# ScalarE's order of exponentials and transposed-probability copies in a two-branch attention kernel

### What is the reference?

```python
s = (jnp.einsum('bqhn,bshn->bhqs', q_nope, k_nope)
     + jnp.einsum('bqhr,bsr->bhqs', q_rope, k_rope)).astype(jnp.float32) * MLA_SCALE
s = jnp.where(chunk_visible(qpos, kpos), s, -jnp.inf)
p = jax.nn.softmax(s, axis=-1).astype(v.dtype)          # dense branch, 8 heads
o = jnp.einsum('bhqs,bshv->bqhv', p, v)
...
idx_score = jnp.einsum('bqh,bqhs->bqs', wi, jax.nn.relu(score)).astype(jnp.float32)
vals, idx = lax.top_k(idx_score, topk)                  # sparse branch, 8 heads
logits = jnp.einsum('bqgrd,bqkgd->bqgrk', q, kg).astype(jnp.float32) * DSA_SCALE
p = jax.nn.softmax(logits, axis=-1).astype(vg.dtype)    # with a relative-position bias
o = jnp.einsum('bqgrk,bqkgd->bqgrd', p, vg)
...
ya = (oa * jax.nn.silu(ga)) @ w_oa
yb = (ob * jax.nn.silu(gb)) @ w_ob
m = jax.nn.sigmoid(ma) * ya + jax.nn.sigmoid(mb) * yb
return x + gate[:, None] * (m @ w_out)
```

### What was edited?

In each pass of ScalarE's loop over units, the old order is both copies of unit `u - 1`, then both exponentials of unit `u`. The new order alternates: first exponential of `u`, first copy of `u - 1`, second exponential of `u`, second copy of `u - 1`. No instruction is added or removed, and the programs of the other engines stay as they are.

```diff
@@ -1343,10 +1343,11 @@
                 for u in range(NU + 1):
                     if u == NU:
                         output_hi(gate_a, 0, range(2), 1, s_gahi)
-                    for s in units[u - 1] if u else ():
-                        turn_out(s)
-                    for s in units[u] if u < NU else ():
-                        exp(s)
+                    for n in range(2):
+                        if u < NU and n < len(units[u]):
+                            exp(units[u][n])
+                        if u and n < len(units[u - 1]):
+                            turn_out(units[u - 1][n])
                     if u == NU - 1:
                         act.wait_ge(s_oev, uses - 1)
                         output_hi(gate_a, 0, range(4), 0, s_gahi)
```

### What did one profiled run look like?

How to read it: one execution, slowest core, us unless ns; L and a number is a source line. 1 busy time by engine, 2 the same in 40 slices (tenths; PEclk the granted TensorE clock), 3 DMA queues, 4 the chain that set the end, 5 groups by cost and what they waited for, 6 DMA issues and landing times.

```text
span 1103.3 us, 20161 instructions
## 1 busy us (share of the span) xinstructions
PE 1048.9 (95%) x7804; PEld 930.1 (84%) x7804; DVE 742.0 (67%) x1528; ACT 486.4 (44%) x1084; POOL 369.8 (34%) x216
## 2 busy tenths in 40 slices
PE   6999999999999999999989999999999999999995
PEld 4797889788789889899969888887888888879994
DVE  4638996866688776756672699957565432695656
ACT  4535664424444444413253557543344443451322
POOL 1433573331212233143344338342221222223330
PEclk9999998999999999899999999989999999999998
DMA  9554123102144444325414112221112211442422
GB/s 364 220 169 138 57 72 106 40 26 71 40 149 138 158 154 140 101 86 178 136 59 151 59 59 66 62 88 39 59 43 87 69 58 58 134 135 77 148 69 81
DMA packets 33774, 114.27 MB, mean 104 GB/s; under 512 B 4616, under 2 KB 5352, under 8 KB 31760
## 3 DMA queue, kind: packets, MB, share of 16 engines
q1 hardware_dynamic: 32352, 110.47, 30.1%
q10 hardware_dynamic: 1328, 2.53, 0.6%
HBM read 105.86 MB, written 7.12 MB: 102 GB/s over the span
## 4 chain that ended last, share of the span: by engine, by line
PE 73%; DVE 15%; POOL 3%; ACT 3%; issue 3%; DMA 2%; SPq 1%; POOLq 0%; DVEq 0%; ACTq 0%
PE pj L726 18%; PE pj L728 17%; PE pj L727 17%; PE po L1015 3%; PE ps L941 3%; PE turned L984 3%; PE ps L954 2%; DVE top L1471 2%; DMA wide<-in_ada 2%; POOL w_lo L1724 2%; DVE gate_b L1472 1%; DVE h_lo L1618 1%; PE ps L958 1%; PE po L1001 1%; PE ps L928 1%
## 5 line engine op out<-in xcount | busy, mean ns | idle before, releaser
L726 PE MATMUL pj<-h_hi,w_hi 128*128 128x272 f32 x1776 | 530.5, 299 | 15.2 <-DVE h_lo L1618 5.0
L728 PE MATMUL pj<-h_lo,w_hi 128*128 128x272 f32 x1776 | 517.1, 291 | 0.0
L727 PE MATMUL pj<-h_hi,w_lo 128*128 128x272 f32 x1776 | 514.7, 290 | 0.0
L1724 POOL TENSOR_TENSOR w_lo<-ring,w_hi 128x1024 fp32r<-128x1024 f32 (+1 forms) x122 | 293.0, 2402 | 567.7 <-ACT w_hi L1109 567.6
L726 PEld LDWEIGHTS pj<-h_hi,w_hi 128*128 128x128 f32 x1776 | 338.8, 191 | 36.5 <-issue 18.7
L727 PEld LDWEIGHTS pj<-h_hi,w_lo 128*128 128x128 f32 x1776 | 339.3, 191 | 0.2
L728 PEld LDWEIGHTS pj<-h_lo,w_hi 128*128 128x128 f32 x1776 | 338.1, 190 | 0.0
L1109 ACT ACTIVATE w_hi<-ring 128x1024 fp32r<-128x1024 f32 (+1 forms) x122 | 128.1, 1050 | 154.3 <-PE pj L728 124.8
L1610 DVE CUSTOM_DVE_ANT_0 squares<-ring,silu_c 128x1024 f32<-128x1024 f32 x64 | 82.4, 1287 | 1.6
L1335 ACT ACTIVATE wide<-pj 128x272 f32<-128x272 f32 x64 | 25.3, 395 | 124.6 <-PE pj L728 124.6
L1300 ACT ACTIVATE pT<-turned 128x128 f32<-128x128 f32 (+3 forms) x128 | 48.8, 432 | 68.9 <-PE turned L984 68.8
(11 more groups left out here) (300 smaller groups left out, 1411.5 us busy)
## 6 DMA issues: line engine op xcount, KB each, us to landing
ring<-in_wts SPq DMA_DIRECT2D x150, 512.0 KB, 3.5
wide<-in_xT SPq DMA_DIRECT2D x4, 1088.0 KB, 5.8
wide<-in_ada SPq DMA_DIRECT2D x3, 1024.0 KB, 20.0
ring<-in_wts SPq DMA_DIRECT2D x6, 384.0 KB, 3.0
x_between<-wide ACTq DMA_DIRECT2D x8, 272.0 KB, 2.2
wide<-x_between SPq DMA_DIRECT2D x2, 1088.0 KB, 5.5
bias_p<-in_ada SPq DMA_DIRECT2D x2, 1024.0 KB, 8.5
bias_p<-bias_rows SPq DMA_DIRECT2D x1, 2048.0 KB, 9.1
```

The source lines that it names most:

```text
L726: pe.matmul(out, hi, h_hi[:, k, half(b)], start=(k == first), stop=False)
L727: pe.matmul(out, lo, h_hi[:, k, half(b)], start=False, stop=False)
L728: return pe.matmul(out, hi, h_lo[:, k, half(b)], start=False, stop=(k == stop))
L1724: pool.tensor_tensor(w_lo[:, slot, 0:width], ring[:, ring_slot[splits[n]], 0:width], w_hi[:, slot, 0:width].bitcast(F32), ALU.subtract).th ...
```

### How fast was the old version?

| | |
|---|---|
| median of 3 runs | 1105.13 us (1103.38 to 1106.84) |
| the profiled execution | 1105.13 us, span 1103.3 us |
| mean granted TensorE clock | 0.977 |
| PE busy | 1048.9 us (95%) |
| PE weight load busy | 930.1 us (84%) |
| DVE busy | 742.0 us (67%) |
| ACT busy | 486.4 us (44%) |
| POOL busy | 369.8 us (34%) |
| chain that ended last, by engine | PE 73%, DVE 15%, POOL 3%, ACT 3%, issue 3%, DMA 2% |

### Did it help?

Run time went up by 1.4%.

The kernel with the new order took 1122.29 us (1119.6 to 1122.82) against 1105.91 us before: a ratio of 1.0145 (95% interval 1.0131 to 1.0160), so 14.5 to 17.7 us slower. That is the predicted direction, but more than twice the predicted 6.9 us, and outside the range. The profiled execution of after took 1121.35 us, with a span of 1119.6 us and a mean granted TensorE clock of 0.966 (before: 0.977).

A forecast was written before the change was run, and what follows sets the result against it. TensorE was taken to set the pace in most units, with losses only where VectorE's row maximum is late: 3.0 + 3.5 + 1.4 = 8 us, taken as 6.9 for absorption; predicted 1112.0 us, range 1107.0 to 1116.0.

The forecast's parts named there:

- In most units the reorder is hidden behind a projection of about 3 us: Most attention units: both copies still end before the projection between transposes and value matmuls does, so no gain or loss.
- About 1.5 us in each layer's dense half: Top-k in the dense half: value matmuls wait for the late row maximum, so scores start later; about 1.5 us a layer.
- the forecast of 1.75 us for the held matmuls: Dense half: two exponentials, two copies and value matmuls come first, so scores start at about 749.4, 1.75 us later.
- The 0.3 us that were to come back: Dense half: 0.3 us taken off the 1.75 us, for a first exponential that starts earlier in the unit before.
- the strongest way to no loss: Earlier exponentials let VectorE normalise and select sooner, late maxima vanish, time stays 1104.5 us; chances 0.14 same, 0.02 faster.
- 3.5 us in the sparse half of layer 0: Sparse half of layer 0, VectorE busy on modulation: value matmuls begin near 369.5 instead of 365.96, 3.5 us later.
- 0.7 us a layer at the end of the attention: End of each attention: the two copies fall between VectorE's late maximum and the gates' casts, perhaps 0.7 us a layer.

### Why the prediction had the direction and the mechanism, but half the size

A layer's attention is 36 units of work, and ScalarE makes one pass of its loop for each of them. The main cause of the 16.4 us is shown: in three of ScalarE's 72 attention passes VectorE is late with the row maximum, because it works on the top-k selection (layers 0 and 1, dense half) or on the modulation's dot products (layer 0, sparse half), and the new order puts the copies of already turned probabilities behind exponentials that wait for that maximum. TensorE's value matmuls then stand 2.50, 2.29 and 2.50 us, and its clock falls to half speed behind each wait. With the new order in these three passes alone the kernel was 13.0 us slower (ratio 1.0117, interval 1.0096 to 1.0139). With the old order there and in their neighbours, and the new one in the other 64 passes, it was 2.9 us slower by the ratio (interval 1.2 to 4.5). With 10 of 16 selection rounds and half of each dot product left out, so that VectorE is nearly always in time, the two orders were 1.5 us apart (1102.05 and 1103.5 us).

Point by point:

- **In most units the reorder is hidden behind a projection of about 3 us: right.** Outside the stretches and single units named here all are the same within 0.1 us. The Trainium skill's advice in "Perfetto Trace Analysis", section "Optimization Strategy", to look for the gaps on the engine that limits and for what releases them, is what separates these cases: ScalarE's idle time in front of the exponentials grew from 20 to 88 us for the prompt's steps (12.3 + 7.6 before, 58.7 + 29.5 after), while that in front of the copies fell from 68.8 to 1.3 us, and nearly all of this cost nothing. The trace agrees with it in that the waits with a price are TensorE's own for the copies, 1.3 us before and 11.9 us after.

- **About 1.5 us in each layer's dense half: right in kind, mis-sized in layer 0.** The stretch around the late exponentials (units 2 and 3) grew by 3.7 us in layer 0 and 2.1 us in layer 1. With 20 transposes of the identity put in each of the three waits, so that the clock stayed full, both grew by 1.85 us, near the forecast of 1.75 us for the held matmuls. (745.57, from which the value matmuls were called done, is their start; the sum does not use it.) The 0.3 us that were to come back did not: the first exponential did start about 0.3 us earlier in the pass before, but the normalisation behind it took 2.27 us instead of 1.94 us, and the next one started no sooner. In both traces it ended 0.15 us behind a subtraction of GpSimd (line 1724 before, 1725 after), which ended at 198.21 and 199.22 us: by these rows the earlier start was lost beside that neighbour. The late maxima did not vanish either, which the prediction had named as the strongest way to no loss.

- **3.5 us in the sparse half of layer 0, at the late exponential at 367.11 us: size nearly right, place wrong.** The stretch grew by 3.9 us, 3.7 us of it without the clock's fall, but the wait of 2.29 us came one unit earlier, where the exponential had also been late with the value matmuls already running, as in these lines of the trace before:

```profile
356.90 0.66 PE L1015 MATMUL po<-pT,vb 128*64 128x128 f32 x8
...
357.36 0.62 ACT L1288 ACTIVATE probs<-logit,negmax 128x384 f32<-128x384 f32 x1 [2.93 <-DVE negmax L1554]
```

  The prediction had the row of the later one only. The two are one chain: with the first wait filled by transposes and the clock full, TensorE waited 1.3 us at the later unit and the stretch still took 21.5 us. VectorE's chain sets its end.

- **0.7 us a layer at the end of the attention, from the copies that fall between a late maximum and the casts of the gates: right as a delay, but only some of it is carried on.** Cut at the same matmuls, the last unit's value matmuls came 0.73 us later in both layers, with a wait of 0.86 and 0.87 us that the kernel before did not have. Here they are in layer 1, before and after:

```profile
985.26 1.09 PE L1015 MATMUL po<-pT,vb 128*64 128x128 f32 x16
```

```profile
1002.33 1.09 PE L1015 MATMUL po<-pT,vb 128*64 128x128 f32 x16 [0.87 <-ACT pT L1300]
```

  At the next projection, which waits for VectorE in both kernels, 0.46 us of it was left in either layer. The same 0.7 us stands in the traces of the two partly changed kernels that have the new order in the last pass, and not in those of the two that have the old one there. It does not show in the length from the last unit of layer 1 to the end (0.1 us less after), since the clock fell at other places behind it.

- **The step that failed is one that is absent: the granted clock.** The prediction counted waits and took TensorE's pace as fixed. Its waits were nearly right: 7.4 us in the three stretches and 0.9 us at the two ends, where its terms summed to 8 us, of which it took 6.9 us as some should be absorbed. But the three passes alone cost 13.0 us. In the three stretches the clock was at 1.00 before and at 0.81, 0.92 and 0.90 after; over the whole profiled execution it was 0.977 before and 0.966 after. The page "TensorE: Matmul & The Clock Gate" of the Trainium skill, Part 1, says that the gate follows how busy TensorE has been, and that the same kernel meets it at another phase from run to run. The traces agree with the first where the waits are filled with transposes (1.00 in all three stretches), though the clock also fell at the narrow matmuls of units 7 and 8, with TensorE busy throughout by the profile. The second fits two traces of the kernel before, whose units 7 and 8 took 15.7 and 14.0 us in one and 14.1 and 15.7 us in the other.

- **The sum.** By the traces: 7.4 us are waits that VectorE sets, 2.3 us the clock's falls right behind them, 0.4 us unit 17, whose value matmuls have no projection ahead of them. Another 4.7 us are units 7 and 8, around narrow matmuls of the sample tokens, where the clock was lower in the new order's trace (17.2 us in each layer against 15.7 and 14.0 us), and 1.4 us lie ahead of the attention. The 0.9 us at the two ends are offset by the clock's falls lying otherwise. The 4.7 and 1.4 us are not tied to the order there: with the new order only in passes 5 to 10, the ones around the narrow matmuls, the kernel took 1107.36 us against 1107.35 us, and its units 7 and 8 took 14.0 us in each layer, while they took 17.2 us in layer 1 of the kernel that had the new order in the three late passes alone. The part ahead of the attention is code that the change does not touch. The kernel with the new order in 64 passes, 2.9 us slower, has the 0.4 us of unit 17 and the 0.9 us of the ends; so has the one with the new order in 52 of them, without passes 5 to 10, which was 1.0 us slower (interval -0.2 to 2.2). These 1.3 us lie inside both intervals.

- **Open** is why the kernel with the new order in three passes was 13.0 us slower, when its trace places 9.7 us in them. The clock is the likely place: its four executions had a mean granted clock of 0.963 to 0.968, the thirteen of the kernel before that were timed with them 0.972 to 0.982. By (1 - clock) x span that is on average 12.6 us of full speed missing on top, of which the three stretches hold 6.8 us; the rest was lost elsewhere. Falls come and go there: a wait of 2.3 us at line 862, between the two attentions, which every kernel has, was followed by 3.4 us of half clock in the trace of the new order, and not in the first one of the old. Whether a new wait makes later falls likelier is not shown: the kernel with the new order in 64 passes, which has no wait of over 1.5 us in its attention, had 4.2 us more missing than the kernel before too, and its two parts had not.

- **The range.** 1107 to 1116 us could hold the waits, but had no room for a clock that answers to them.

### What carries over to other kernels?

On an engine that works in program order, put first what is already free to run, and behind it what waits for a slower engine. The profile shows the risk before the change: each line where the engine waits for a late producer while other work of its own is done just ahead of it. Look at all such lines, not only the longest; and on TensorE count a new wait of over 2 us, as those here, twice: as a wait and as a possible stretch of half clock behind it, unless the engine would only have waited at the next unit.

### What did the runs show of the hardware?

- Waits of TensorE of 2.3 to 2.5 us were followed each time, at three places in each of two kernels, by a stretch at the lower of its two levels (1.2 instead of 2.4 GHz): a mean granted clock of 0.81, 0.92 and 0.90 over 18.2, 21.7 and 16.6 us. Waits of 0.8 and 1.2 us in the same units of the kernel before left it at 1.00, and so did waits of 1.29 to 1.35 us in the kernel whose long waits were filled with 20 transposes of the identity each. The fall is not sure, though: one wait of 2.3 us for VectorE, at line 862 between the two attentions, stands in all ten traces of this case, and 3.4 us of half clock lie at its end in eight of them; in the first trace of the kernel before, and in that with the new order in 52 passes, they do not.
- The clock also fell with TensorE busy throughout, around the 128x32 matmuls of the sample values: units 7 and 8 took 14.0, 15.7 or 17.2 us at a clock of 1.00, 0.89 or 0.80, and which of them differed between layers and between traces of the same kernel.
- A VectorE instruction beside one of GpSimd took longer: the normalisation of 128x256 took 1.94 and 2.27 us, ending 0.15 us behind GpSimd's subtraction of 128x1024 in both traces, where the same instruction took 0.35 us right behind it.
- Repairing the clock gave back less than its arithmetic: (1 - 0.92) x 21.7 = 1.7 us were missing in the stretch in the sparse half of layer 0, but at full clock it was only 0.2 us shorter, since TensorE then waited for VectorE's chain.
